# Decoder step, mLSTM heads: the eight sample sequences taken in pairs on the two halves of the TensorE array

## The diff under test

The sequences are taken two at a time, in stage 2 of jobs 0 to 3 alone. Their two states are the moving operands of matmuls with 64 stationary columns each, which write partitions 0 to 63 and 64 to 127 of bank 3; their two updates are matmuls over 64 rows each (partitions 0 to 63, and 64 to 127, where kws and the masked values now have a copy), which write banks 6 and 7. The order is one half, then the other, for each i. VectorE masks both in one operation on 128 partitions, and adds the updates in two. One more matmul in stage 1 of job S, with a stationary matrix of two stacked identities (fold), adds the two halves of inter_s to the numerator in PSUM.

```diff
+            def pair_at(p, stage):
+                return p if p < 4 and stage == 2 else None
...
@@ SyncE: store both states of the pair, then load both of the next
+                                for b in (2 * j, 2 * j + 1):
+                                    sp.wait_ge(*K["seq_upd"](h * 8 + b + 1))
...
+                                if j < 3:
+                                    for b in (2 * j, 2 * j + 1):
+                                        sp.wait_ge(*c_out[b % 2](h * 64 + 16 * (j + 1)))
+                                        load_state(h, b + 2)
@@ ScalarE
+                            if t == 8:
+                                act.activation(vx[64:P, t, 0:DH], ps[64:P, t % 3, 0:DH], ACT.Copy)
...
+                        act.activation(kws[64:P, :], ps[0:64, 4, 0:DH], ACT.Copy, scale=tk[0:64, 8, 1:2])
                         act.activation(kws[0:64, :], ps[0:64, 4, 0:DH], ACT.Copy, scale=tk[0:64, 8, 1:2]).then_inc(K["kw_done"].sem, 1)
@@ VectorE
-                        dve.tensor_scalar(vb[0:64, :], vx[0:64, 8, 0:DH], M["seq_mask"][0:64, b:b + 1], None, ALU.mult).then_inc(K["prep"].sem, 1)
+                        dve.tensor_scalar(vb[:, :], vx[:, 8, 0:DH], pair_mask[:, j:j + 1], None, ALU.mult).then_inc(K["prep"].sem, 1)
...
+                    def pair(h, j):
+                        dve.wait_ge(*K["seq_mm"](h * 4 + j + 1))
...
+                            dve.scalar_tensor_tensor(out=inter_s[:, 0:DH], in0=ps[:, 3, 256:512], scalar=pair_w[:, j:j + 1],
                                                      in1=inter_s[:, 0:DH], op0=ALU.mult, op1=ALU.add).then_inc(*own.one())
...
+                            dve.scalar_tensor_tensor(out=cs[:, o, :, :], in0=cs[:, o, :, :], scalar=ap_[:, 8 + b:9 + b], in1=new,
+                                                     op0=ALU.mult, op1=ALU.add).then_inc(K["seq_upd"].sem, 1)
@@ VectorE, stage 0: the sequence is gone
-                        b = seq_at(p, 0)
-                        if b is not None:
-                            sequence(h, b)
                         dve.wait_ge(*K["e_done"](h * NJ + p + 1))
@@ TensorE
+                    def pair(h, p):
...
+                        for o in range(2):
+                            pe.wait_ge(*c_in[o](h * 64 + 16 * (j + 1)))
                         for i in range(2):
-                            pe.matmul(ps[:, 7, 0:DH], q[:, i, SEQ:TQ], cs[:, s, i, :], start=(i == 0), stop=(i == 1))
...
+                            for o in range(2):
+                                pe.matmul(ps[64 * o:64 * o + 64, 3, 256:512], q[:, i, SEQ:T], cs[:, o, i, :], start=(i == 0), stop=(i == 1))
+                        pe.wait_ge(*K["prep"](h * 4 + j + 1))
                         for i in range(2):
-                            ins = pe.matmul(ps[:, 6, 256 * i:256 * i + 256], kws[:, 128 * i:128 * i + 128], vb[:, :], start=True, stop=True)
+                            for o in range(2):
+                                r = slice(64 * o, 64 * o + 64)
+                                dst = ps[:, 6 + o, 256 * i:256 * i + 256]
+                                ins = pe.matmul(dst, kws[r, 128 * i:128 * i + 128], vb[r, :], start=True, stop=True)
                         ins.then_inc(K["seq_mm"].sem, 1)
@@ TensorE, stage 0
                             pe.wait_ge(*K["c_upd"](h * 8 + (p if p <= 4 else p - 1)))
+                            if p <= 4:
+                                pe.wait_ge(*K["seq_upd"](h * 8 + 2 * p))
...
-                        sequence(h, p, 0)
@@ TensorE, stage 1
+                        if not chunk:
+                            ins = pe.matmul(ps[0:L, 5, 0:DH + 1], fold[:, :], inter_s[:, :], start=False, stop=True)
```

More of the change, by code:

```diff
@@ L40 @@
 EPS = 1e-6
-HEAD_STEPS = 142
+HEAD_STEPS = 140
 BIG = 1.0e30
@@ L1408, in heads @@
             w_mask = ar.put("w_mask", [64, NSEQ])
+            pair_mask = ar.put("pair_mask", [P, NSEQ // 2])
+            pair_w = ar.put("pair_w", [P, NSEQ // 2])
+            fold = ar.put("fold", [P, 64])
             qn = ar.put("qn", [64, NSEQ])
@@ L1419, in heads @@
             kws = ar.put("kws", [P, DH])
-            inter_s = ar.put("inter_s", [64, DH + 1])
+            inter_s = ar.put("inter_s", [P, DH + 1])
             vb = ar.put("vb", [P, DH])
@@ L1451, in place @@
                 return (False, None, SEQ, 64, 8) if c == "S" else (True, c, c * CHUNK, CHUNK, c)
-            def seq_at(p, stage):
-                return 2 * p + stage // 2 if p < 4 and stage != 1 else None
+            def pair_at(p, stage):
+                return p if p < 4 and stage == 2 else None
             def zc_out(n, w):
@@ L1495, in body @@
                         for kind, a, stage in EVENTS:
[L1496 to L1503, removed]
+                            if kind == "stage" and pair_at(a, stage) is not None:
+                                j = pair_at(a, stage)
+                                for b in (2 * j, 2 * j + 1):
+                                    sp.wait_ge(*K["seq_upd"](h * 8 + b + 1))
+                                    dst = O["C_sample"][0, b].rearrange("h (i p) e -> p h i e", p=P)[:, bass.ds(h, 1), :, :].squeeze(1)
+                                    sp.dma_start(dst, cs[:, b % 2, :, :]).then_inc(c_out[b % 2].sem, 16)
+                                if j < 3:
+                                    for b in (2 * j, 2 * j + 1):
+                                        sp.wait_ge(*c_out[b % 2](h * 64 + 16 * (j + 1)))
+                                        load_state(h, b + 2)
                             if kind == "unit" and a % 6 == 5:
@@ L1538, in _ @@
                     pool.wait_ge(*K["ones_made"](2))
-                    pool.memset(kws[64:P, :], 0.0).then_inc(K["ones_made"].sem, 1)
-                    pool.memset(vb[64:P, :], 0.0).then_inc(K["ones_made"].sem, 1)
-                    pool.wait_ge(*K["ones_made"](4))
+                    pool.memset(inter_s[64:P, DH:DH + 1], 0.0).then_inc(K["ones_made"].sem, 1)
+                    pool.wait_ge(*K["ones_made"](3))
                     with pool.Fori(0, H) as h:
@@ L1709, in stage_head @@
                         dve.wait_ge(*own.now())
+                        for o in range(2):
+                            dve.tensor_scalar(pair_w[64 * o:64 * o + 64, :], M["seq_mask"][0:64, o:NSEQ:2], tk[0:64, 8, 2:3], None,
+                                              ALU.mult).then_inc(*own.one())
                         dve.tensor_scalar(w_mask[:, :], M["seq_mask"][0:64, :], tk[0:64, 8, 2:3], None, ALU.mult).then_inc(K["staged"].sem, 1)
@@ L1734, in conv, with prep @@
                                 dve.wait_ge(*own.now())
-                    def prep(h, b):
-                        dve.tensor_scalar(vb[0:64, :], vx[0:64, 8, 0:DH], M["seq_mask"][0:64, b:b + 1], None, ALU.mult).then_inc(K["prep"].sem, 1)
+                    def prep(h, j):
+                        dve.tensor_scalar(vb[:, :], vx[:, 8, 0:DH], pair_mask[:, j:j + 1], None, ALU.mult).then_inc(K["prep"].sem, 1)
                     def normalisers(h):
-                        dve.tensor_tensor(qn[:, :], w_mask[:, :], ps[0:64, 7, 272:280], ALU.mult).then_inc(*own.one())
+                        dve.tensor_tensor(qn[:, :], w_mask[:, :], ps[0:64, 3, 16:24], ALU.mult).then_inc(*own.one())
@@ L1743, in normalisers @@
                         link(dve.tensor_tensor(n_new[:, :, :], hn0[:, :, :], bc(ap_[:, 8:16], 1, 2), ALU.mult))
-                        dve.tensor_reduce(inter_s[:, DH:DH + 1], qn[:, :], mybir.AxisListType.X, ALU.add).then_inc(*own.one())
+                        dve.tensor_reduce(inter_s[0:64, DH:DH + 1], qn[:, :], mybir.AxisListType.X, ALU.add).then_inc(*own.one())
                         dve.tensor_tensor(M["n_out"][:, :, :, bass.ds(h, 1)].squeeze(3), n_new[:, :, :],
-                                          ps[:, 7, 256:272].rearrange("p (i b) -> p i b", i=2), ALU.add).then_inc(*own.one())
@@ L1748, in sequence @@
[L1748 to L1752, removed]
+                                          ps[:, 3, 0:16].rearrange("p (i b) -> p i b", i=2), ALU.add).then_inc(*own.one())
+                    def pair(h, j):
+                        dve.wait_ge(*K["seq_mm"](h * 4 + j + 1))
+                        if j == 0:
                             normalisers(h)
-                        if b == 0:
-                            dve.tensor_scalar(inter_s[:, 0:DH], ps[0:64, 7, 0:DH], w_mask[:, 0:1], None, ALU.mult).then_inc(*own.one())
+                            dve.tensor_scalar(inter_s[:, 0:DH], ps[:, 3, 256:512], pair_w[:, 0:1], None, ALU.mult).then_inc(*own.one())
@@ L1756, in sequence @@
                         else:
-                            dve.scalar_tensor_tensor(out=inter_s[:, 0:DH], in0=ps[0:64, 7, 0:DH], scalar=w_mask[:, b:b + 1],
+                            dve.scalar_tensor_tensor(out=inter_s[:, 0:DH], in0=ps[:, 3, 256:512], scalar=pair_w[:, j:j + 1],
```

(66 more changed lines are left out.)

## The computation

```python
def step(carry, inp):                 # for sequence b of the samples: one step of L = 8 rows
    C, n, m = carry
    ...
    num = (w_inter[..., None] * jnp.einsum('blhd,bhde->bhle', qb, C)
           + jnp.einsum('bhls,bshe->bhle', s, vb))
    den = w_inter * jnp.einsum('blhd,bhd->bhl', qb, n) + jnp.sum(s, axis=-1)
    h = num / jnp.maximum(jnp.abs(den), jnp.exp(-m_t))[..., None]
    ...
    kw = kb * jnp.swapaxes(jnp.exp(g - m_new[..., None]), 1, 2)[..., None]
    C_new = a_prev[..., None, None] * C + jnp.einsum('bshd,bshe->bhde', kw, vb)
    n_new = a_prev[..., None] * n + jnp.sum(kw, axis=1)
```

## Baseline

| | |
|---|---|
| median of three runs | 2992.83 us (2991.95 to 2999.29) |
| profiled execution | 2989.8 us, span 2988.0 us |
| TensorE matmul busy | 2835.2 us, 95% of the span |
| VectorE busy | 1450.3 us, 49% |
| ScalarE busy | 866.1 us, 29% |
| granted TensorE clock, mean | 0.975 of full speed |

### Its profile

The page is one execution under the profiler, slowest core; times in us unless marked ns, Lnnn a source line. Parts: engine busy times, 40 slices in busy tenths (PEclk is TensorE's granted clock), DMA queues, the critical chain, the costliest instruction groups (busy, mean ns, idle before and its releaser), DMA issues. The chain is left out here.

```text
span 2988.0 us, 44372 instructions
## 1 busy us (share of the span) xinstructions
PE 2835.2 (95%) x17505; PEld 2754.0 (92%) x17505; DVE 1450.3 (49%) x2990; ACT 866.1 (29%) x1396; POOL 132.4 (4%) x195
## 2 busy tenths in 40 slices
PE   5899999999999898999998999999899999999997
PEld 3799999999999888988998998999799999999996
DVE  4655454554444735335445443634773434444346
ACT  5422222222212422342333234234531111111114
POOL 2100000000003000000000000000200000000002
PEclk7899999999999999999999999999999999999998
DMA  7133323322110114211121221221111111111111
GB/s 231 44 98 99 98 84 98 98 84 93 62 57 5 54 50 118 64 43 55 57 64 32 66 75 32 69 62 59 50 39 46 42 42 42 42 42 42 42 43 60
DMA packets 167522, 192.98 MB, mean 65 GB/s; under 512 B 7760, under 2 KB 157036, under 8 KB 167349
## 3 DMA queue, kind: packets, MB, share of 16 engines
q1 hardware_dynamic: 166962, 191.12, 20.1%
q10 hardware_dynamic: 342, 0.15, 0.0%
q0 software_dynamic: 96, 0.00, 0.0%
HBM read 172.38 MB, written 18.87 MB: 64 GB/s over the span
## 5 line engine op out<-in xcount | busy, mean ns | idle before, releaser
L521 DVE SCALAR_TENSOR_TENSOR xT<-ps,gate_p,xT 128x384 f32<-128x384 f32 (+1 forms) x624 | 348.1, 571 | 115.9 <-PE ps L801 97.6
L907 PE MATMUL ps<-hhi,mw_hi 128*128 128x384 f32 (+1 forms) x1152 | 393.8, 342 | 9.5 <-DVE mw_lo L1694 7.6
L738 DVE TENSOR_TENSOR hf<-st,ps 128x384 f32<-128x384 f32 x132 | 70.2, 532 | 642.6 <-PE ps L822 640.5
L908 PE MATMUL ps<-hlo,mw_hi 128*128 128x384 f32 (+1 forms) x1152 | 378.9, 329 | 0.0
L909 PE MATMUL ps<-hhi,mw_lo 128*128 128x384 f32 (+1 forms) x1152 | 378.5, 329 | 0.0
L820 PE MATMUL ps<-hhi,wa_hi 128*128 128x384 f32 (+1 forms) x1056 | 350.4, 332 | 16.6 <-DVE wa_lo L728 13.7
L821 PE MATMUL ps<-hlo,wa_hi 128*128 128x384 f32 (+1 forms) x1056 | 348.2, 330 | 0.0
L822 PE MATMUL ps<-hhi,wa_lo 128*128 128x384 f32 (+1 forms) x1056 | 347.7, 329 | 0.0
L820 PE MATMUL ps<-hhi,wb_hi 128*128 128x384 f32 (+1 forms) x1056 | 346.5, 328 | 0.2 <-DVE wb_lo L728 0.2
L822 PE MATMUL ps<-hhi,wb_lo 128*128 128x384 f32 (+1 forms) x1056 | 346.4, 328 | 0.0
L821 PE MATMUL ps<-hlo,wb_hi 128*128 128x384 f32 (+1 forms) x1056 | 346.3, 328 | 0.0
(11 more groups left out here) (303 smaller groups left out, 5170.5 us busy)
## 6 DMA issues: line engine op xcount, KB each, us to landing
ada_raw<-in_w_ada SPq DMA_DIRECT2D x36, 1024.0 KB, 5.1
mw_raw<-in_w_in SPq DMA_DIRECT2D x32, 1024.0 KB, 5.9
wa_raw<-in_w_ffn_in SPq DMA_DIRECT2D x22, 1024.0 KB, 5.1
wb_raw<-in_w_ffn_in SPq DMA_DIRECT2D x22, 1024.0 KB, 5.1
wo_raw<-in_w_ffn_out SPq DMA_DIRECT2D x22, 1024.0 KB, 5.0
ada_raw<-in_w_ada_final SPq DMA_DIRECT2D x8, 1024.0 KB, 5.3
cs<-in_state_mlstm_C SPq DMA_DIRECT2D x32, 256.0 KB, 2.8
out_C_sample<-cs SPq DMA_DIRECT2D x32, 256.0 KB, 2.2
```

The costliest lines, as they stand in the source:

```text
L521: ins = dve.scalar_tensor_tensor(out=xT[:, m, t0:t0 + wp], in0=ps[:, bank, 0:wp], scalar=gate_p[:, m:m + 1], in1=xT[:, m, t0:t0 + wp], op0 ...
L738: dve.tensor_tensor(M["hf"][:, n, 0:w], M["st"][:, n, 0:w], ps[:, up_bank("b", b, i, n), 0:w], ALU.mult).then_inc(C["hidden"].sem, 1)
L907: pe.matmul(out, wh, xh, start=(j == 0), stop=False)
L908: pe.matmul(out, wh, xl, start=False, stop=False)
```

## On the chip

Change in run time: -0.34%.

The kernel with the change takes 2981.1 us, median of 17 runs (2976.13 to 2987.38); the kernel before took 2991.95 us beside it (17 runs). The ratio is 0.9966, 95% interval 0.9959 to 0.9974: 0.34% faster, 10.85 us by the medians.

What follows compares the result with a forecast made beforehand. TensorE, busy for 95% of the span, was taken to set the head stage's time. Terms 21 - 5 - 1.7 - 3 - 7 + 6 were given as about 11 us off, so 2981 us, range 2969 to 3000.

Steps and rivals of the forecast that it cites:

- How far the halves overlap: Pair's state and update passes: eight passes take about five slots, saving 1.3 us a pair, 21 us in all.
- What the joints cost: Around a pair's matmuls: entering and leaving the divided array costs an estimated 0.3 us a pair, 5 us in all.
- VectorE's pair after job 2: Stage 0 of job 3 waits for VectorE's whole pair, no unit between: some 1.7 us a head, 7 us.
- the old wait on cs: TensorE's 3.1 us wait on cs, said to mostly go with the change.
- The copies ahead of the first stage: Two more ScalarE copies ahead of the first kw_done: about 0.7 us more each, 3 us.
- The wait on q: TensorE's 3.7 us wait on q, placed after job 2 and said to mostly go.
- The fold: Adding the two halves of inter_s to the numerator: two more TensorE passes a head, costing 1.7 us.
- The forecast's way to the slower side: Halves take turns for fp32, passes stay in line: some 8 us cost, 3001 us; slower by over 0.3% had chance 0.13.

## Afterwards

### Why the prediction was right in its time and wrong in three of its terms

The kernel was forecast at 2981 us and takes 2981.1 us (2991.95 before, ratio 0.9966, 0.9959 to 0.9974). The main cause is the one forecast: TensorE runs the two sequences of a pair side by side in the two halves of its array. With both sequences put on the same half instead, at the same count and shapes of passes (which leaves out the odd sequences' own results), the kernel took 3013.35 us (ratio 1.0074), and eight passes took 1.87 and 1.92 us where they take 1.01 and 1.07 us on two halves. The halves are worth 1.71 us a pair, 27.4 us in all, more than the change brings; most of that goes again on dividing the array, on copies and on a wait.

That the time was met to the microsecond is luck. The largest gain and the largest cost were both forecast too small, by about 6 and 5 us, and the two misses cancel. The terms as they were written also add up to 10.3 us, not to the "about 11" that stands there. One by one:

- **How far the halves overlap: missed, too small.** The forecast kept the two passes of a matmul in order in front of the other half's, which gave five slots for eight passes and 21 us. The chip needs four slots of 0.22 us: two passes start within the first 0.22 us of a group, and this stays so when the loops are turned, so that all matmuls of one half stand ahead of those of the other (2982.34 us, ratio 0.9974, against 0.9966). TensorE did not have to be given neighbours. The Trainium skill, TensorE: Matmul & The Clock Gate, section "The mechanism" of Part 3, says that matmuls keep strict program order in their starts and ends. The starts in the turned order do not fit that: passes written behind the first half's four start beside them, and the measurement decides.
- **What the joints cost: missed, too small.** The forecast put 0.3 us a pair on dividing the array and joining it again, 5 us. Of the 1.71 us a pair that the halves bring, 1.09 us are left from the transposes ahead of a pair to the unit behind the next stage 0 (7.90 us before, 6.81 us after), so about 0.62 us a pair, 9.9 us in all, is lost around the passes. This is a remainder and not a direct reading. Mixing the two groups, with two changes of division more a pair, cost 0.35 us a pair (2985.26 us, ratio 0.9985): 0.17 us a change. Three changes a pair at that price would be 0.5 of the 0.62 us, an estimate; the other 0.1 us is not explained. The Trainium skill, TensorEngine Tiling (Array Packing), section "Key Properties", says that a change of tiling mode drains TensorE; a price of 0.17 us fits that, though no row shows the drain itself. A price stood in the trace of the kernel before: two passes of 257 columns in job S, that of the 64 sample rows, on a 64 by 64 part, took 1292.69 - 1292.12 = 0.57 us to the next matmul, where two on the full array took 0.43 us.
- **VectorE's pair after job 2: right.** No unit of projection matmuls stands between the pair in stage 2 of job 2 and stage 0 of job 3 to fill TensorE, and the forecast put 7 us on the wait there, with the 3.1 us of the old wait on cs gone. It is 7.4 us. With TensorE made to wait for VectorE's masked read alone, and not for its two state updates, it falls to 2.4 us and the kernel to 2976.39 us.
- **The copies ahead of the first stage: right.** Two more ScalarE copies stand ahead of the weighted keys (kws) that TensorE waits for at the start of a head. 3 us forecast; that wait went from 2.8 to 6.3 us, 3.5 us more.
- **The wait on q: missed.** The forecast had most of its 3.7 us go, as if it stood after job 2, and so counted 6 us of waits as gone where about 3 went. The rows of 1 us a head stand after job 5, the next place without a unit: in the kernel before, TensorE waits 0.95 us for q at 1314.72 us, a hundred microseconds into a head. The wait is 3.7 us after, too.
- **The fold: counted, but nearly free.** 1.7 us forecast for the matmul that adds the two halves of inter_s to the numerator. It takes 1293.80 - 1293.22 = 0.58 us a head, 2.3 us. In three heads TensorE waited for VectorE behind it anyway (0.94 us, now 0.43 us), and from the matmul ahead of the fold to the transposes of stage 2 it is 6.02 us before (1298.14 - 1292.12) and after (1298.67 - 1292.65). Only the last head, which has no such wait, pays for it: 5.53 us (2044.72 - 2039.19) where it was 5.01 us (2056.20 - 2051.19), 0.5 us in all.

The row of the wait on q in the kernel before:

```profile
1314.72 0.44 PE L1925 MATMUL ps<-ident,kk 128*128 128x128 f32 x2 [0.95 <-ACT q L1608]
```

Put together, from the traces: -27.4 + 9.9 (joints) + 3.5 (copies) + 4.3 (waits on cs, 7.4 - 3.1) + 0.5 (fold) = -9.2 us. Read directly, from the first matmul of a head to the transposes of stage 2 in job S, the changed kernel is ahead by 3.09, 3.16, 3.01 and 2.61 us in the four heads, 11.9 us; the 2.7 us between the two are not broken down. The medians differ by 10.85 us and the two profiled spans by 9.7 us. The spans also hold what the change does not touch: the first head starts at 1213.50 us in the profile before and at 1217.12 us in the one after, and anywhere from 1212.9 to 1217.1 us in the six profiled kernels with the pairs.

The forecast's way to the slower side, the halves taking turns, was put at 3001 us, some 8 us above the kernel before, though the joints, the fold and the copies that it names add up to 9.7 us by its own figures. With both sequences on one half the kernel took 3013.35 us: the joints cost twice what was forecast, the wait after job 2 came on top, and in that profile part of the heads ran at a lower clock.

### What to carry to other kernels

Here eight fp32 passes on two halves of the array, by columns or by rows, took the slots of four, whichever half stood first in the stream; but each change of division cost some 0.17 us, so a group between changes has to hold many passes (here eight, which saved 0.86 us). Before work is moved next to a place where TensorE has no filler, look at what the other engine must finish there, and let TensorE wait for the part that it needs, not for the last semaphore of the group. A wait that is to be credited as gone has first to be found in time, not only by its line.

### What the runs showed of the hardware that was not expected

With all matmuls of one half of the array written ahead of the other's, passes of the second half start beside the first half's although four passes of that half stand ahead of them (two starts within 0.22 us, and one when both sequences share a half); which part of the path to the array brings this about is left open, since only starts were seen.

A wait of TensorE after job 2 was followed by a lower clock in some executions and heads, and not in others. Stretches behind job 2 in the second head, first of a kernel that differs from the changed one only in that all matmuls of one half stand ahead of the other's, then of the changed kernel (us; busy us of TensorE matmuls, weight loads, VectorE, ScalarE, GpSimd; granted clock; DMA share; GB/s):

```profile
1515.20:1518.40 3.20, 1.39 (x11) 1.03 (x10) 2.59 (x5) 1.76 (x2) 0.00 (x0) 1.00 0.18 59
1518.40:1523.60 5.20, 5.20 (x27) 5.20 (x26) 0.58 (x2) 0.40 (x1) 0.00 (x0) 0.67 0.52 169
```

```profile
1518.00:1524.00 6.00, 4.17 (x30) 3.93 (x30) 2.86 (x7) 2.16 (x3) 0.00 (x0) 1.00 0.40 134
```

In the first, TensorE had been busy for 1.39 of 3.20 us, and then the clock was at its lower level (1.2 GHz) for most of a stretch: 5.2 us at a mean of 0.67. From the last two passes of stage 0 (m_rows, sel) to the first of stage 1 on the values (vx, s_t) it took 1524.28 - 1518.13 = 6.15 us, and 1525.24 - 1520.62 = 4.62 us in the changed kernel: 1.5 us lost. The changed kernel had the same wait there in its profile (1.83 us against 1.81) and kept the full clock. A few microseconds between such variants are therefore not to be explained by their code alone.
